# A mixed-layer transformer kernel: the output projection split along its contraction, wider copies of the linear-attention scores, and another order in the expert slots

### What is the reference?

```python
def first_block(x, ...):
    for l in range(DEPTH):                                    # DEPTH = 2
        h = rmsnorm(x, attn_norm[l])
        (q, kc, vc, ksl, vsl, kwn, vwn, gts, gq, gk, gv, ga, gr, uv) = split_columns(h @ w_in[l])
        o_nsa = nsa_mixer(q, kc, vc, ksl, vsl, kwn, vwn, gts, ...)  # columns 0 to 511
        o_gla = gla_mixer(gq, gk, gv, ga, gr, ...)                  # columns 512 to 767
        o_sg = spatial_gating(uv, ...)                              # columns 768 to 1023
        x = x + jnp.concatenate([o_nsa, o_gla, o_sg], axis=-1) @ w_out[l]
        h = rmsnorm(x, ffn_norm[l])
        x = x + (jax.nn.silu(h @ w_gate[l]) * (h @ w_up[l])) @ w_down[l]
    return rmsnorm(x, final_norm)

def hier_moe(h, ...):                                         # in the second block
    ...
    for e in range(N_EXPERTS):                                # 32
        a = jax.nn.silu(hf @ w_e_gate[e]) * (hf @ w_e_up[e])
        out = out + gates[:, e:e + 1] * (a @ w_e_down[e])
```

### What was edited?

- The gla scores of four heads are written to four neighbouring banks, level by level, and each level's masked copy takes all four heads (128 x 512) at once. The copies of the last group also become one.
- The output projection is cut into two halves of the contraction by two halves of the columns. The pieces with the later half of the contraction (gla and gating, columns 512 to 1023 of nat) run inside the sparse attention: one after the turned probabilities of unit 1, one ahead of the turned compressed probabilities. The other two follow the attention. Each is added to x when it is done.
- The turned outputs are rounded by ScalarE straight from the bank, and VectorE takes the low part from the bank, with no copy to xT.
- Weight conversions of ScalarE and VectorE in the attention and behind it are put in another order, and the softmax of unit 1 stands ahead of the gelu.
- In the expert slots the output's scaling stands ahead of the slot's fourth conversion on both engines.

```diff
--- before.py
+++ after.py
@@ -127,19 +127,21 @@
...
-N_CROSS = TT * 2 * GH
+N_LEVEL = TT * 2
 LAYER_USES = (
...
     + [(4, "z0"), (5, "z1"), (7, "aT"), (6, "gpre"), (7, "gqkT"), (4, "z2"), (5, "z3"), (4, "z4"), (5, "z5")]
-    + [(n % 4, f"gs{n}") for n in range(N_CROSS + GH)]
+    + [(4 * (n % 2) + h, f"gs{n}_{h}") for n in range(N_LEVEL + 1) for h in range(GH)]
     + [(4, "z6"), (5, "z7"), (6, "sgu"), (4, "z8"), (7, "gla"), (5, "z9"), (6, "qT0"), (7, "qT1"), (6, "kT"), (7, "cT")]
...
     + [(3, "cmp")]
-    + [(6 + (3 * u + j) % 2, f"pT{u}_{j}") for u in range(4) for j in range(3)]
+    + [(6 + j % 2, f"pT0_{j}") for j in range(3)] + [(7, "oT2"), (6, "oT3")]
+    + [(7 - j % 2, f"pT1_{j}") for j in range(3)] + [(6, "w0_0"), (7, "w0_1")]
+    + [(6 + (3 * u + j) % 2, f"pT{u}_{j}") for u in range(2, 4) for j in range(3)] + [(6, "w1_0"), (7, "w1_1")]
     + [(4 + t, f"o{k}_{t}") for k in range(3) for t in range(TT)]
     + [(3, "hcT"), (3, "kc"), (3, "kcT"), (2, "cs0"), (3, "cs1"), (3, "cpT")]
-    + [(6 + g % 2, f"oT{g}") for g in range(4)]
-    + [(4, "w0"), (5, "w1"), (4, "w2"), (5, "w3")]
+    + [(6, "oT0"), (7, "oT1")]
+    + [(4, "w2_0"), (5, "w2_1"), (0, "w3_0"), (1, "w3_1")]
     + [(6 + g % 2, f"fT{g}") for g in range(4)]
@@ -210,7 +212,8 @@
...
             pass
-        bank = [ctx.enter_context(nc.psum_tensor(f"bank{b}", [P, 512], F32)) for b in range(8)]
+        banks = ctx.enter_context(nc.psum_tensor("banks", [P, 8, 512], F32))
+        bank = [banks[:, b, :] for b in range(8)]
@@ -621,6 +624,19 @@
...
+            def out_piece(l, i):
+                kh, half = 1 - i // 2, i % 2
+                w = weights(piece(l, P_OUT + i), (P_OUT + i) % SLOTS)
+                acts(l, 4 + 2 * (i // 2) + 2)
+                for t in range(TT):
+                    out = wait_empty(pe, l, f"w{i}_{t}")
+                    for k in range(4):
+                        kk = 4 * kh + k
+                        ins = three(out[:, :], (xT_hi[:, kk, t * P:(t + 1) * P], xT_lo[:, kk, t * P:(t + 1) * P]),
+                                    (w[0][:, k * 512:(k + 1) * 512], w[1][:, k * 512:(k + 1) * 512]), k == 0, k == 3)
+                ins.then_inc(released, 1)
             def acts(l, n):
@@ -737,26 +753,24 @@
...
                 pe.wait_ge(once("decayed_ready"), l + 1)
-                for n in range(N_CROSS):
-                    t, lg, h = n // 8, n // 4 % 2, n % 4
-                    rows = slice(DK * h, DK * h + DK)
-                    out = wait_empty(pe, l, f"gs{n}")
-                    for j in range(4):
-                        lev = 4 * lg + j
-                        if lev < len(LEVELS):
-                            o = (lev + 1) * SEQ + t * P
-                            k_, q_ = E[rows, o:o + P], QE[rows, o:o + P]
-                        else:
-                            k_, q_ = gk[rows, t * P:(t + 1) * P], gq[rows, t * P:(t + 1) * P]
-                        ins = pe.matmul(out[:, j * P:(j + 1) * P], k_, q_, start=True, stop=True)
-                    fill(l, f"gs{n}", ins)
-                for h in range(GH):
-                    rows = slice(DK * h, DK * h + DK)
-                    out = wait_empty(pe, l, f"gs{N_CROSS + h}")
-                    fill(l, f"gs{N_CROSS + h}",
-                         pe.matmul(out[:, 0:P], E[rows, 0:P], QE[rows, P:SEQ], start=True, stop=True))
+                for n in range(N_LEVEL + 1):
+                    t, lg = n // 2, n % 2
+                    outs = [wait_empty(pe, l, f"gs{n}_{h}") for h in range(GH)]
+                    for j in range(4 if n < N_LEVEL else 1):
+                        for h in range(GH):
+                            rows = slice(DK * h, DK * h + DK)
+                            lev = 4 * lg + j
+                            if n == N_LEVEL:
+                                k_, q_ = E[rows, 0:P], QE[rows, P:SEQ]
+                            elif lev < len(LEVELS):
+                                o = (lev + 1) * SEQ + t * P
+                                k_, q_ = E[rows, o:o + P], QE[rows, o:o + P]
+                            else:
+                                k_, q_ = gk[rows, t * P:(t + 1) * P], gq[rows, t * P:(t + 1) * P]
+                            ins = pe.matmul(outs[h][:, j * P:(j + 1) * P], k_, q_, start=True, stop=True)
+                            if j == 3 or n == N_LEVEL:
+                                fill(l, f"gs{n}_{h}", ins)
                 rows_piece(l, P_Q1, "z6")
@@ -820,11 +834,14 @@
...
                 prob_transposes(l, 0, 4, Sb)
+                pe.wait_ge(once("late_out_ready"), l + 1)
+                transposes(l, ["oT2", "oT3"], nat[:, :, 512:1024])
                 compress(1)
...
                 prob_transposes(l, 1, 4, Sb)
+                out_piece(l, 0)
@@ -864,6 +881,7 @@
...
                     fill(l, f"cs{par}", ins)
+                out_piece(l, 1)
                 pe.wait_ge(once("cmp_probs_ready"), l + 1)
@@ -878,9 +896,9 @@
...
                 pe.wait_ge(once("mixers_ready"), l + 1)
-                transposes(l, [f"oT{g}" for g in range(4)], nat)
-                for i in range(4):
-                    rows_piece(l, P_OUT + i, f"w{i}", after=None if i else 4)
+                transposes(l, ["oT0", "oT1"], nat)
+                out_piece(l, 2)
+                out_piece(l, 3)
                 pe.wait_ge(normed, l * 2 + 2)
@@ -1119,6 +1137,15 @@
...
                     act.activation(d, s_, ACT.Copy).then_inc(acts_hi, 1)
+                act.wait_ge(acts_hi, l * acts_per_layer + n0 + len(names))
+            def turned_hi(l, names, n0):
+                for n, name in enumerate(names):
+                    g = int(name[2:])
+                    src = wait_filled(act, l, name)
+                    act.activation(xT_hi[:, 2 * g:2 * g + 2, :], src[:, :].rearrange("p (c t) -> p c t", c=2),
+                                   ACT.Copy).then_inc(acts_hi, 1)
                 act.wait_ge(acts_hi, l * acts_per_layer + n0 + len(names))
@@ -1255,23 +1282,24 @@
...
                 pT_evac(l, 0, 4, pT)
-                ahead(l, 12)
+                turned_hi(l, ["oT2", "oT3"], 4)
+                soft(l, 1, 4, Sb, False)
                 wait_piece(act, piece(l, P_CMPV + 1))
                 act.activation(hid2, bank[3][64:128, :], ACT.Copy).then_inc(once("cmp_rows"), 1)
-                ahead(l, 13)
+                ahead(l, 12)
+                act.wait_ge(pv_done, l * 2 + 1)
+                pT_evac(l, 1, 4, pT)
                 act.wait_ge(once("cmp_sum"), l + 1)
...
                 act.wait_ge(once("hidden_ready"), l + 1)
-                soft(l, 1, 4, Sb, False)
-                act.wait_ge(pv_done, l * 2 + 1)
-                pT_evac(l, 1, 4, pT)
+                ahead(l, 13)
                 soft(l, 2, 4, Sb, False)
...
                 act.sem_inc(once("hcT_ready"), 1)
+                ahead(l, 14)
                 wait_filled(act, l, "o0_1")
@@ -1280,15 +1308,16 @@
...
                 act.wait_ge(once("cmp_exp_ready"), l + 1)
+                ahead(l, 15)
                 src = wait_filled(act, l, "cpT")
...
                 act.sem_inc(once("cpT_ready"), 1)
-                split_hi(l, [f"oT{g}" for g in range(4)], 4)
-                for i in range(4):
-                    ahead(l, P_OUT + i)
+                turned_hi(l, ["oT0", "oT1"], 6)
+                ahead(l, 16)
                 norm(l, 1)
+                ahead(l, 17)
                 split_hi(l, [f"fT{g}" for g in range(4)], 8)
@@ -1410,8 +1439,8 @@
...
                     upper_next(h, par, 2)
+                    output_hi(s - 1, s, 3)
                     upper_next(h, par, 3)
-                    output_hi(s - 1, s, 3)
                 upper_next(h, par, 4)
@@ -1499,6 +1528,24 @@
...
                 lower(total - 1)
+            def turned_lo(l, names, n0):
+                for n, name in enumerate(names):
+                    g = int(name[2:])
+                    dve.wait_ge(acts_hi, l * acts_per_layer + n0 + n + 1)
+                    src = bank[use_of(l, name)[0]][:, :].rearrange("p (c t) -> p c t", c=2)
+                    empty(l, name, tt(xT_lo[:, 2 * g:2 * g + 2, :], src, xT_hi[:, 2 * g:2 * g + 2, :].bitcast(F32),
+                                      ALU.subtract))
+                    wait_emptied(dve, l, name)
+                    dve.sem_inc(acts_ready, 1)
+            def add_out(l, i):
+                wait_piece(dve, piece(l, P_OUT + i))
+                for t in range(TT):
+                    xs_ = x[:, t, (i % 2) * 512:(i % 2) * 512 + 512]
+                    empty(l, f"w{i}_{t}", tt(xs_, bank[use_of(l, f"w{i}_{t}")[0]][:, :], xs_, ALU.add))
+                    wait_emptied(dve, l, f"w{i}_{t}")
@@ -1696,25 +1743,25 @@
...
                 then(dve.memset(AT[:, 0:2, :], 0.0))
-                for n in range(N_CROSS):
-                    t, lg, h = n // 8, n // 4 % 2, n % 4
-                    src = wait_filled(dve, l, f"gs{n}")
-                    then(dve.memset(wait_carrier, 0.0))
```

(55 more changed lines are left out.)

### What did one profiled run look like?

The page is one execution under the profiler, slowest core; times in us unless marked ns, Lnnn a source line. Parts: engine busy times, 40 slices in busy tenths (PEclk is TensorE's granted clock), DMA queues, the critical chain, the costliest instruction groups (busy, mean ns, idle before and its releaser), DMA issues.

```text
span 2060.2 us, 29098 instructions
## 1 busy us (share of the span) xinstructions
PE 1823.9 (89%) x10816; PEld 1621.0 (79%) x10816; DVE 1349.6 (66%) x1571; ACT 1050.9 (51%) x1025; POOL 0.2 (0%) x4
## 2 busy tenths in 40 slices
PE   4988699978978899959998899589999999999995
PEld 4887699968866899949888798568888888888884
DVE  3886454446884454445443536578888888888885
ACT  2436234434153333433232543268888888888883
POOL 0000000000000000000000000000000000000000
PEclk9887899988776999979987899789999999999998
DMA  5222145551221255534331043248888888888882
GB/s 209 83 103 103 62 151 188 188 184 68 77 103 42 82 204 183 183 130 165 115 110 62 22 146 131 108 159 318 328 332 318 327 331 317 328 331 318 329 330 109
DMA packets 53563, 379.79 MB, mean 184 GB/s; under 512 B 6080, under 2 KB 6256, under 8 KB 8176
## 3 DMA queue, kind: packets, MB, share of 16 engines
q1 hardware_dynamic: 52096, 374.78, 48.6%
q10 hardware_dynamic: 1392, 3.97, 0.6%
HBM read 377.68 MB, written 1.05 MB: 184 GB/s over the span
## 4 chain that ended last, share of the span: by engine, by line
PE 53%; DVE 8%; ACT 6%; issue 5%; DVEq 0%; ACTq 0%
PE bank L569 14%; PE bank L571 14%; PE bank L570 14%; PE bank L1042 4%; ACT w_hi L1376 3%; DVE expert_r L2260 2%; PE bank L662 2%; PE bank L636 2%; PE bank L648 1%; DVE arena L1444 1%; PE bank L1059 1%; ACT arena L1135 1%; PE bank L620 1%; ACT arena L1145 1%; ACT nat L1108 1%
## 5 line engine op out<-in xcount | busy, mean ns | idle before, releaser
L1444 DVE TENSOR_TENSOR w_lo<-raw,w_hi 128x2048 fp32r<-128x2048 f32 x301 | 687.7, 2291 | 274.6 <-ACT w_hi L1097 224.4
L1097 ACT ACTIVATE w_hi<-raw 128x2048 fp32r<-128x2048 f32 x146 | 279.0, 1911 | 436.9 <-PE bank L571 412.3
L569 PE MATMUL bank<-w_hi,xT_hi 128*128 128x256 f32 (+2 forms) x1104 | 352.3, 319 | 6.8 <-DVE xT_lo L1444 2.9
L571 PE MATMUL bank<-w_lo,xT_hi 128*128 128x256 f32 (+2 forms) x1104 | 347.5, 315 | 0.0
L570 PE MATMUL bank<-w_hi,xT_lo 128*128 128x256 f32 (+2 forms) x1088 | 340.7, 313 | 0.0
L1376 ACT ACTIVATE w_hi<-raw 128x2048 fp32r<-128x2048 f32 x155 | 297.3, 1919 | 83.7 <-PE bank L571 81.2
L569 PE MATMUL bank<-xT_hi,w_hi 128*128 128x256 f32 x968 | 280.2, 290 | 1.5 <-DVE xT_lo L1444 1.4
L570 PE MATMUL bank<-xT_hi,w_lo 128*128 128x256 f32 x968 | 277.5, 287 | 0.0
L571 PE MATMUL bank<-xT_lo,w_hi 128*128 128x256 f32 x968 | 277.1, 286 | 0.0
L569 PEld LDWEIGHTS bank<-w_hi,xT_hi 128*128 128x128 f32 x1104 | 215.7, 195 | 21.0 <-DVE xT_lo L1444 3.8
L571 PEld LDWEIGHTS bank<-w_lo,xT_hi 128*128 128x128 f32 x1104 | 215.1, 195 | 11.7
(11 more groups left out here) (279 smaller groups left out, 2481.3 us busy)
## 6 DMA issues: line engine op xcount, KB each, us to landing
raw<-in_stream SPq DMA_DIRECT2D x301, 1024.0 KB, 4.8
xT<-in_stream SPq DMA_DIRECT2D x52, 1024.0 KB, 4.8
lc<-in_lc ACTq DMA_DIRECT2D x3, 570.5 KB, 3.6
cc<-in_cc SPq DMA_DIRECT2D x1, 1249.0 KB, 8.9
x<-in_x SPq DMA_DIRECT2D x1, 1024.0 KB, 4.9
out<-nat SPq DMA_DIRECT2D x1, 1024.0 KB, 4.0
lrow<-in_lrow ACTq DMA_DIRECT2D x3, 288.0 KB, 4.7
arena<-in_masks SPq DMA_DIRECT2D x1, 512.0 KB, 13.2
```

What stands on the lines that cost most here:

```text
L569: pe.matmul(out, stat[0], mov[0], start=first, stop=False)
L571: return pe.matmul(out, stat[0], mov[1], start=False, stop=last)
L1097: act.activation(w_hi[:, s, :], raw[:, s, :], ACT.Copy).then_inc(hi_ready, 1)
L1444: return dve.tensor_tensor(out, a_, b_, op)
```

### How long did it take before?

| | before |
|---|---|
| time, median of 3 (lowest to highest) | 2076.35 us (2072.52 to 2080.64) |
| the profiled execution's own time; its span | 2061.99 us; 2060.2 us |
| mean granted TensorE clock | 0.911 |
| TensorE matmul busy | 1823.9 us (89%) |
| VectorE busy | 1349.6 us (66%) |
| ScalarE busy | 1050.9 us (51%) |
| one conversion of a piece on ScalarE in the slots (L1376) | 1.92 us |
| one conversion of a piece on VectorE (L1444) | 2.29 us |

### What did the forecast say?

VectorE was taken to bound the scores, TensorE's matmuls the output projection, and TensorE, with waits for the output, the slots. Savings of 10 + 14 + 9 = 33 us took 2076 to 2043 us, range 2017 to 2068.

### What happened to the run time?

Run time went down by 3.1%.

The changed kernel takes 2010.67 us (median of 4, 2010.31 to 2010.95), beside 2074.43 us for the kernel before on the same chip: a ratio of 0.9691 (95% interval 0.9663 to 0.9719), 3.1% faster.

The account below looks back on a forecast made before the run.

Parts of the forecast that it names:

- Linear-attention scores: Score copies of four heads at once, VectorE the slower engine there: 5 us saved a layer, 10 us in all.
- The estimate of the copies themselves: Second layer's scores: 64 copies of 128 columns, 19.1 us, become 16 of four heads, about 11 us; 8 us less.
- the discount: Projection pieces behind the scores, paced by TensorE, keep part of the 8 us; 5 us a layer counted.
- Output projection: Half the projection moves into attention waits: about 14 us leaves the tail, 7 given back a layer; 14 us in all.
- Expert slots: 35 slots: output ready up to one ScalarE conversion (1.92 us) sooner, removing most of TensorE's 10.1 us wait: 9 us.
- The strongest way to the other side: Early pieces delay softmax and conversions, slots wait 0.8 us each for weights: 28 us lost, 20 gained, 2088 us; slower 0.06.

### Why the time fell twice as far as forecast

The main cause: in three places TensorE waited for another engine, and the change shortened these waits or filled them with work. It waited for VectorE's copies of the linear-attention scores (19.1 us a layer, now 11.6), within the sparse attention (idle 16.6 and 16.9 us in the two layers, now 9.9 and 9.2), and in each expert slot for the output that it puts back to the tokens (0.22 us shown as idle each time, now only before the first). In the profiled executions, 51.4 us apart, the layers lost 37.4 us, the expert slots 16.2 us, and the unchanged second block gained back 2.2 us. Putting back the copies of one head cost 22.1 us in the layers, putting the two early pieces behind the attention 16.4 us, and putting back the order in the slots 16.4 us there: 54.9 us together, where the traces differ by 51.4. The forecast of 33 us had the direction and the three places right. What failed were sizes: the scores and the slots counted too small, the early pieces of the output projection priced at too low a clock, and in the slots the conversion of the wrong engine named. Another 8 to 12 us of the medians stood in no term of the forecast, and no changed instruction explains them.

**Linear-attention scores: forecast 10 us, measured 18.2 in the traces and 19.5 by putting them back.** Two steps failed. The estimate of the copies themselves, an operation on 512 columns in place of four on 128, was good: 64 copies of 299 ns became 16 of 724 ns, 19.1 us became 11.6. But the small operations around the copies shrank as well, the memsets from 0.9 us to 0.2 and the copies of the last group from 1.2 to 0.7, so that about 9 us a layer stood to be saved, not 8 (the gaps between all these stayed, 4.1 and 3.8 us). The other step was the discount: I let TensorE's projection pieces, which follow the scores, keep 3 of the 8 us. They kept nothing. With the old copies put back, the stretch up to the gating output took 9.7 us longer in layer one and 9.8 us longer in layer two. TensorE had looked busy there (88.4 of 96 us in layer one), but that was in part waiting shown as busy: its 136 score matmuls, for which VectorE had to empty the banks, count for 24.1 us before and for 7.1 us after, with 3.6 and 7.5 us of idle time ahead of them, and the whole stretch for 73.0 of 87.4 us. TensorE waits for VectorE there still, only for less long. A busy engine that is fed one bank at a time by a slower one doesn't bound the stretch. The two widths give the price of an instruction: 384 columns more cost 425 ns, 1.11 ns each, which leaves about 157 ns that a copy costs whatever its width, if the cost is linear in the columns. The Trainium skill's page "Perfetto Trace Analysis" (section "Optimizing Scalar/DVE Operations") advises to group operations on a saturated VectorE, because each instruction pays for its data access, about 125 ns where it reads PSUM. The trace agrees in kind; here it is 157 ns by these two widths.

**Output projection: forecast 14 us, measured 18.3 in the traces and 16.4 by running the early pieces late.** Right within 4 us. I forecast 14 us a layer off the tail (the projection behind the attention) and 7 us given back in the attention. The tail lost 12.2 and 11.6 us, and the attention grew by 4.0 and 1.5 us; so the tail gave 2 us less and the attention took 3 to 5.5 us less. With the two pieces run late the attention was only 2.4 and 3.4 us shorter and the tail 12.6 and 10.4 us longer. What I missed is that the filled waits raise the clock: the granted clock of the attention was 0.72 and 0.68 before, 0.71 and 0.73 with the pieces late, 0.79 and 0.80 with them early. I had priced each piece at 6 to 9 us, at the low clock that their own presence lifts; the two together made TensorE busy 9.2 and 10.5 us longer in the attention. The step that failed here is this price. The other changes around the projection (the turn without a copy, the softmax put forward, the order of the conversions) gave only 2.1 us in both layers together, by the same run. The Trainium skill's "TensorE: Matmul & The Clock Gate" (Part 1, The HAM clock gate) calls the lower of the two levels the default state, which activity releases. The trace agrees: with 53 to 56 more matmuls in the same stretch, more of it ran at 2.4 GHz and less at 1.2.

**Expert slots: forecast 9 us, measured 16.2 in the traces and 16.4 by putting the order back.** The place was right, the term too small. I took the 10.1 us of idle time that the trace of before shows ahead of the put-back matmuls, and treated the 20.5 us before their weight loads as mostly hidden. They were not: a slot went from 19.33 to 18.83 us, 0.50 us each. The starts of the matmuls show where. From the last one ahead of the put-back to its first it is 0.61 us before and 0.23 after, though only 0.21 us of it counts as idle; the eight of the put-back then take 1.96 us to the next start before, and 1.85 after. I also named the wrong conversion. ScalarE's (1.92 us) explains little: with ScalarE's order alone put back the slots lost 4.5 us of the 16.4. The other 11.9 us came only when VectorE's order was put back too, its own conversion of 2.29 us ahead of the low part of the output.

**The rest: 8 to 12 us that no changed instruction explains.** The medians are 63.8 us apart, and 59.8 in a second measurement, the profiled executions 51.4. The kernel before varied from 2061.66 to 2080.64 us, its trace being of one of the quickest, the changed kernel from 2010.31 to 2015.87. Four traces with one part of the change put back show where such time can go: the second block and routing, the same instructions in all, took 492.9 to 500.4 us, against 486.0 in both traces of the changed kernel and 483.8 in that of before. The granted clock is what differs. Here is the place with the longest stretch at the lower of the two clock levels (half of the full clock), with the score copies of one head put back, and then the same instructions in the changed kernel (71 of VectorE with 30.59 us in both), 10.2 us shorter at a mean granted clock of 0.88 in place of 0.72:

```profile
1116.10:1194.60 78.50, 72.09 (x410) 65.04 (x410) 30.59 (x71) 33.08 (x93) 0.00 (x0) 0.72 0.09 32
```

```profile
1094.10:1162.40 68.30, 60.12 (x412) 54.85 (x412) 30.59 (x71) 33.42 (x93) 0.00 (x0) 0.88 0.11 37
```

Shown is that the same instructions get different clocks there in kernels that differ elsewhere; no kernel was caught doing both, as the two traces of the changed kernel agree. That all nine timed executions of the changed kernel had the short form is argued from their times, which lie within 5.6 us. That the slower executions of the kernel before lose their time in this place is likely and not shown, since none of them was traced. Why the changed kernel gets the better clock stays open: a kernel that differs from it only in the slots, which come later, took at least 11 us more than its slots account for in each of its four runs. The chip is not excluded either. The four kernels with one part put back all ran on one chip, and the changed kernel was not timed beside them; the kernel before was no slower there (2068.44 us, against 2074.43 and 2071.91 in the other two measurements).

**The strongest way to the other side**, early pieces that delay each softmax unit and a later conversion for which TensorE waits, did not come: TensorE's waits in the slots are gone, and the attention grew by only 4.0 and 1.5 us for work that takes 12.6 and 10.4 us behind it. The sum of that case was also wrong by itself: 28 us lost against 20 gained gives 2084 us, not the 2088 written.

### What carries over to other kernels?

A wait of TensorE can be worth more than the idle time that a profile shows for it (0.50 us a slot here, where 0.22 was shown), so compare the starts of the matmuls. Work moved into such gaps can lift the clock of the whole stretch; price it at the clock that the filled stretch will have. Where one engine empties the banks that another fills one at a time, the busy share of the filling engine says little; find who ends its waits, then give the slower one wider instructions. When two engines hand a result on in turn, look in the order of both for what stands ahead of it; here ScalarE's order was worth 4.5 us and VectorE's 11.9 on top of it. And compare medians and traces apart: one trace of a kernel whose runs spread by 19 us left 12 us of the difference unexplained.

### What did the runs show of the hardware?

- A masked VectorE copy from the banks took 299 ns for 128 columns and 724 ns for 512 that stride over four banks with one mask broadcast to four heads. A plain copy of 512 columns took 689 ns from one bank and 692 ns from four; reading across banks cost nothing that shows.
- The same 2520 matmuls of the second block took 403.5 us at a mean granted clock of 0.89 and 415.4 us at 0.86, in two kernels that are the same up to there.
- Two pieces of the output projection in the gaps of the attention lifted its granted clock from 0.71 and 0.73 to 0.79 and 0.80. Behind the attention they took 12.6 and 10.4 us, and within it they made it 2.4 and 3.4 us longer.
- Where a put-back matmul waited for its input, 0.21 us was shown as idle and 0.64 us ahead of its weight load, while the start came 0.38 us later than without the wait. The idle time of the matmuls alone understates such a wait.
